# A two-block transformer kernel on eight cores: the modulation vectors summed on VectorE alone, in two sums

**Profiler page.** How to read it: one execution, slowest core, us unless ns; L and a number is a source line. 1 busy time by engine, 2 the same in 40 slices (tenths; PEclk the granted TensorE clock), 3 DMA queues, 4 the chain that set the end, 5 groups by cost and what they waited for, 6 DMA issues and landing times. The chain is left out here.

```text
span 2014.5 us, 23919 instructions; the slowest of 8 cores (1987.7 to 2014.5 us)
## 1 busy us (share of the span) xinstructions
PE 1760.8 (87%) x9345; PEld 1272.0 (63%) x9345; DVE 1133.8 (56%) x2079; ACT 696.5 (35%) x1141; POOL 108.5 (5%) x132
## 2 busy tenths in 40 slices
PE   6999999999999999999999899999979955544444
PEld 5877777787777877777778687777745431121111
DVE  5565476586877676466577576863143510074333
ACT  4333445354344442444545334542132110011101
POOL 0000000000000000000000000001000010014321
PEclk7999999999999999999999888899978976665555
DMA  5874367767886794457677975425899999989997
GB/s 191 293 263 168 125 237 247 260 229 256 289 294 259 245 342 171 158 177 256 225 251 240 305 274 218 185 87 173 302 336 340 342 337 344 340 231 292 344 333 286
DMA packets 74816, 515.87 MB, mean 256 GB/s; under 512 B 8688, under 2 KB 9088, under 8 KB 14544
## 3 DMA queue, kind: packets, MB, share of 16 engines
q1 hardware_dynamic: 59696, 422.44, 59.5%
q0 software_dynamic: 15008, 91.91, 14.5%
HBM read 511.95 MB, written 2.36 MB: 255 GB/s over the span
## 5 line engine op out<-in xcount | busy, mean ns | idle before, releaser
L2216 DVE TENSOR_TENSOR pool_r<-pool,pool_r 128x1024 fp32r<-128x1024 f32 x352 | 414.7, 1220 | 160.0 <-ACT pool_r L1744 157.1
L1744 ACT CAST pool_r<-pool 128x1024 fp32r<-128x1024 f32 x352 | 351.4, 1051 | 298.0 <-DMA pool<-in_stream_dram 287.2
L307 PE MATMUL ps<-pool_r,h_r 128*128 128x512 f32 x1056 | 437.3, 414 | 9.2 <-DVE pool_r L2216 7.8
L308 PE MATMUL ps<-pool_r,h_r 128*128 128x512 f32 x1056 | 419.5, 397 | 0.0
L309 PE MATMUL ps<-pool_r,act_r 128*128 128x512 f32 x1024 | 405.8, 396 | 0.0
L307 PEld LDWEIGHTS ps<-pool_r,h_r 128*128 128x128 f32 x1056 | 203.4, 193 | 85.3 <-issue 39.7
L308 PEld LDWEIGHTS ps<-pool_r,h_r 128*128 128x128 f32 x1056 | 203.6, 193 | 40.0 <-issue 1.5
L309 PEld LDWEIGHTS ps<-pool_r,act_r 128*128 128x128 f32 x1024 | 196.1, 192 | 42.8
L364 DVE SCALAR_TENSOR_TENSOR wsmall<-pool,cols,wsmall 128x512 f32<-128x512 f32 x240 | 180.2, 751 | 31.0 <-DMA pool<-in_stream_dram 24.2
L1404 PE MATMUL ps<-pool,z 128*32 128x512 f32 x800 | 128.4, 749 | 57.6 <-DMA pool<-in_stream_dram 54.0
L309 PE MATMUL ps<-pool_r,z_r 128*128 128x512 f32 x352 | 141.1, 401 | 0.0
(11 more groups left out here) (498 smaller groups left out, 2335.8 us busy)
## 6 DMA issues: line engine op xcount, KB each, us to landing
pool<-in_stream_dram SPq DMA_DIRECT2D x400, 1024.0 KB, 7.5
r<-in_w_ple_dram POOLq DMA_DIRECT2D x8, 512.0 KB, 8.8
act<-in_w_uq_dram POOLq DMA_DIRECT2D x6, 576.0 KB, 11.1
act<-in_w_ukv_dram POOLq DMA_DIRECT2D x4, 768.0 KB, 10.9
act<-in_x_dram SPq DMA_DIRECT2D x4, 512.0 KB, 11.4
act<-in_x_dram POOLq DMA_DIRECT2D x4, 512.0 KB, 8.2
first_layer<-act POOLq DMA_DIRECT2D x1, 2048.0 KB, 15.0
act<-first_layer POOLq DMA_DIRECT2D x4, 512.0 KB, 10.2
```

The source lines that it names most:

```text
L307: pe.matmul(out, lhs[0], rhs[0], start=start, stop=False)
L308: pe.matmul(out, lhs[0], rhs[1], start=False, stop=False)
L1744: sc.copy(pool_r[:, RAW + w % HIGH, :], pool_f[:, i % RAW, :]).then_inc(half_high, 1)
L2216: dve.tensor_tensor(pool_r[:, i % RAW, :], pool_f[:, i % RAW, :], pool_r[:, RAW + w % HIGH, :], ALU.subtract).then_inc(half_low, 1)
```

**Timings so far.**

| what | value |
|---|---|
| median of 3 runs | 2003.74 us (1999.96 to 2122.82) |
| the profiled execution | 2016.33 us, span 2014.5 us |
| PE busy | 1760.8 us (87%) |
| DVE busy | 1133.8 us (56%) |
| ACT busy | 696.5 us (35%) |
| DMA | mean 256 GB/s |

**Computes.**

```python
D_MODEL, SEQ, DEPTH, ADA_CHUNKS = 2048, 256, 2, 6

def first_block(x, ...):
    for i in range(DEPTH):
        z = rms_norm(h, norm_g[i]) @ w_in[i]
        ...                                    # three mixers: mla, dsa (top-k), diff
        h = h + mixed @ w_o[i]
        h = h + (p[i] @ w_ple[i]) * jax.nn.sigmoid(h @ w_pg[i])
    return rms_norm(h, final_g)

def _layer(x, ctx, c, c_ctx, ..., w_ada, b_ada, ...):      # second block
    sh1, sc1, gt1, sh2, sc2, gt2 = jnp.split((jax.nn.silu(c) @ w_ada + b_ada)[:, None, :], ADA_CHUNKS, axis=-1)
    csh1, csc1, cgt1, csh2, csc2, cgt2 = jnp.split(jax.nn.silu(c_ctx) @ w_ada + b_ada, ADA_CHUNKS, axis=-1)
    ... _modulate(x, norm1_g, sh1, sc1) @ w_in ...
    ... _modulate(ctx, norm1_g, csh1, csc1) @ w_in ...
    x = x + gt1 * _merge(...)
    x = x + gt2 * _peer(_modulate(x, norm2_g, sh2, sc2), ...)
```

**Change tried.** The eight chunks with two vectors are now also summed on VectorE, as two sums (`mod_rows`, `other_rows`), one for each vector; each block is multiplied twice. Their slots are spread anew, 22 to 47 instead of 28 to 47. The other 16 chunks use the same two sums for even and odd blocks and add them at the end. An operation waits only for the one ahead in its own sum. The second sum lies in what were two of the six high cells, so that four are left. The products on TensorE, ScalarE's copies and the clearing of `mod_rows` go; the turning of a chunk with two vectors takes eight matmuls of one column instead of four of two columns.

```diff
-ADA_SLOTS = ((1, 2, 3, 5), (7, 8, 10, 11), (14, 15, 17, 18), (28, 29, 31, 32), (34, 35, 36, 37), (39, 40, 41, 42), (44, 45, 46, 47),
+ADA_SLOTS = ((1, 2, 3, 5), (7, 8, 10, 11), (14, 15, 17, 18), (22, 24, 26, 28), (30, 32, 33, 35), (37, 38, 40, 41), (43, 44, 46, 47),
              (50, 52, 54, 56), (60, 61, 63, 64), (67, 68, 70, 71), (74, 75, 77, 78), (80, 81, 82, 83))
...
-RAW, HIGH = 10, 6
+RAW, HIGH = 10, 4
...
+        other_rows = pool_f[:, RAW + HIGH, 0:CHUNK]
...
-        def ada_pe(pe, a, j):
-
-            if a >= 1 and j == 0:
-                pe.wait_ge(ada_rows, a)
-                pe.wait_ge(ada_done, a)
-            for q in range(PIECE_KT):
-                i = A_AT[a, j, q // 2]
-                if q % 2 == 0:
-                    pe.wait_ge(raw_full[i % RAW // 2], 16 * (i // RAW + 1))
-                k = PIECE_KT * j + q
-                mm = pe.matmul(ps[32 * q:32 * q + 2, 7, :], cols[:, C_SILU + 2 * k:C_SILU + 2 * k + 2],
-                               pool_f[:, i % RAW, q % 2 * CHUNK:(q % 2 + 1) * CHUNK], start=(j == 0), stop=(j == 3), tile_position=(0, 32 * q))
-                if q % 2:
-                    mm.then_inc(half_done["pe"], 1)
...
-                w, by = pool_f[:, i % RAW, q % 2 * CHUNK:(q % 2 + 1) * CHUNK], col(C_SILU + 2 * (PIECE_KT * j + q))
-                if j == 0 and q == 0:
-                    s = dve.tensor_scalar(mod_rows, w, by, None, ALU.mult)
-                else:
-                    s = dve.scalar_tensor_tensor(mod_rows, w, by, mod_rows, ALU.mult, ALU.add)
-                if q % 2 == 0:
-                    chain(dve, "dve", s)
-                else:
-                    s.then_inc(half_done["dve"], 1)
-                    dve.wait_ge(half_done["dve"], RING_DONE[i][1])
+                w = pool_f[:, i % RAW, q % 2 * CHUNK:(q % 2 + 1) * CHUNK]
+                for r in range(2) if ada_both(a) else (q % 2,):
+                    k = 2 * (PIECE_KT * j + q) + (r if ada_both(a) else 0)
+                    rows, by = (mod_rows, other_rows)[r], col(C_SILU + k)
+                    if j == 0 and q < (1 if ada_both(a) else 2):
+                        s = dve.tensor_scalar(rows, w, by, None, ALU.mult)
+                    else:
+                        dve.wait_ge(*sum_step[r])
+                        s = dve.scalar_tensor_tensor(rows, w, by, rows, ALU.mult, ALU.add)
+                    if q % 2 and r:
+                        s.then_inc(half_done["dve"], 1)
+                        sum_step[r] = (half_done["dve"], RING_DONE[i][1])
+                    else:
+                        s.then_inc(dve_step, 1)
+                        n_step["dve"] += 1
+                        sum_step[r] = (dve_step, n_step["dve"])
             if j == PIECES - 1:
+                if not ada_both(a):
+                    dve.wait_ge(*sum_step[0])
+                    dve.wait_ge(*sum_step[1])
+                    dve.tensor_tensor(mod_rows, mod_rows, other_rows, ALU.add)
                 dve.drain().then_inc(ada_rows, 1)
...
                 if ada_both(a):
-                    mm = pe.matmul(ps[:, 7, 2 * b:2 * b + 2], mod_rows[:, b * P:(b + 1) * P], sel16[:, 0:2], start=True, stop=True)
+                    for r, rows in enumerate((mod_rows, other_rows)):
+                        mm = pe.matmul(ps[:, 7, 2 * b + r:2 * b + r + 1], rows[:, b * P:(b + 1) * P], ones[:, 0:1], start=True, stop=True)
...
-        def ada_act(sc, a):
-            sc.wait_ge(half_done["pe"], RING_DONE[A_AT[a, 3, 1]][1])
-            if a >= 1:
-                sc.wait_ge(ada_turned, a)
-            for q in range(4):
-                c = sc.copy(mod_rows[32 * q:32 * q + 2, :], ps[32 * q:32 * q + 2, 7, :])
-            c.then_inc(ada_rows, 1)
...
-                                if q in slots:
-                                    if q == 28 and slots[0] == 28:
+                                if q == slots[-1] + 1:
+                                    if a0 == 3:
                                         pe.wait_ge(rel_made, 6 * (l + 1))
-                                    for j_, slot in enumerate(slots):
-                                        if slot == q and ada_both(a):
-                                            ada_pe(pe, a, j_)
-                                elif q == slots[-1] + 1:
...
-                                    if slot == q and not ada_both(a0):
+                                    if slot == q:
                                         ada_sum(dve, ADA_LAYER * l + a0, j_)
```

More of the change, by code:

```diff
@@ L168, in layer_order @@
                     for half in range(2) if slot == q else ():
[L169 to L172, removed]
-                        else:
-                            n_dve += 1
-                            done[a_at[a, part, half]] = ("dve", n_dve)
+                        n_dve += 1
+                        done[a_at[l * ADA_LAYER + n, part, half]] = ("dve", n_dve)
     assert len(done) == len(halves)
@@ L192, in left_by @@
         return RING_DONE[max(i for i in range(len(RING)) if i % RAW == cell)]
-    return RING_DONE[W_HALF[max(w for w in range(RING_SPLIT) if w % HIGH == cell - RAW)]]
+    if cell < RAW + HIGH:
+        return RING_DONE[W_HALF[max(w for w in range(RING_SPLIT) if w % HIGH == cell - RAW)]]
+    return None
 def build_program(nc, t):
@@ L210, in two_views @@
             return plain, sb(name + "_r", shape, F32R)
-        pool_f, pool_r = two_views("pool", [P, RAW + HIGH, HALF])
+        pool_f, pool_r = two_views("pool", [P, 4 * PIECES, HALF])
         ring, ring_r = (v[:, 0:2 * PIECES, :].rearrange("p (b i) n -> p b (i n)", i=2) for v in (pool_f, pool_r))
@@ L272, in build_program @@
         n_step = {"act": 0, "dve": 0, "pool": 0}
+        sum_step = [None, None]
         step_sem = {"act": act_step, "dve": dve_step, "pool": pool_step}
@@ L314, in key_piece, with wait_left @@
             return (j % 2, 1 + j // 2) if m else (j, 0)
+        def wait_left(eng, cell):
+            left = left_by(cell)
+            if left:
+                eng.wait_ge(half_done[left[0]], left[1])
+            else:
+                eng.wait_ge(ada_turned, ADA_L)
         def split_act(sc, m, j):
@@ L321, in split_act @@
                 if m == 0:
-                    who, count = left_by(2 * PIECES + 2 * b + i)
-                    sc.wait_ge(half_done[who], count)
+                    wait_left(sc, 2 * PIECES + 2 * b + i)
                 sc.copy(high[:, b, half], ring[:, b, half]).then_inc(half_high, 1)
@@ L876, in load_key @@
                     for i in range(2):
-                        who, count = left_by(2 * b + i)
-                        sp.wait_ge(half_done[who], count)
+                        wait_left(sp, 2 * b + i)
                 sp.dma_start(ring[:, b, :], t["stream"][KEYS0 + m, j]).then_inc(piece_full[b], 16)
@@ L1978, in side @@
                                 high_of_ctx(C_TURN_AT.index(q - 2))
-                        for a0, slots in enumerate(ADA_SLOTS):
-                            if q == slots[-1] + 2 and ada_both(a0):
-                                ada_act(sc, ADA_LAYER * l + a0)
                     sc.wait_ge(consts, 16 * 3)
@@ L2592, in side @@
                                 ada_dve(dve, ADA_LAYER * l + a0)
-                    dve.memset(mod_rows, 0.0)
                     for half in range(2):
```

**Forecast.** TensorE bounds both layers; VectorE would become the limit in the attention stretches. Best possible +16 us per layer, +28 with kept waits, +56 in both: 2004 + 56 = 2060, lowered to 2055 us for partly made-up delays; range 2003 to 2105.

**Outcome.** The kernel now needs 2.9% more time.

The changed kernel took 2064.66 us (median of 4 runs, 2063.47 to 2066.83) against 2004.6 us before: a ratio of 1.0289, 95% interval 1.025 to 1.0329. It is 60 us slower.

The account below looks back on a forecast made before the run.

Parts of the forecast that it names:

- TensorE sets the time, and VectorE becomes the limit in the attention stretches: Attention stretches of both layers: TensorE, busy all 197.00 us, would need 185; VectorE would need 213 and set the time.
- The added volume: Attention stretches: 32 pieces of eight operations at 0.67 us, 86 us more VectorE work per layer, 126.61 becoming 213 us.
- What TensorE gives up: Double chunks: 32 pieces of about 1.0 us leave TensorE, 8 us of turning return; net 25 us, 12 per layer.
- Waits that stay on VectorE: Attention stretches: 10 to 15 us of waits for exponentials and attention results kept, so about 225 us, +28 per layer.
- Four high cells let VectorE's bursts reach TensorE more often: Buffer of rounded halves: VectorE runs two pieces ahead instead of three; given no term of its own.
- its 17.2 us of waiting for rounded halves: VectorE's wait for ScalarE's rounded halves in the kernel before, taken to show it reached the high-cell limit.
- The way to the other side: Added sums fit into VectorE's 70 idle us per stretch and shorter unchained operations; TensorE's 25 us come off: 1979 us.

**Why the prediction was right.**

The main cause of the 60 us is the volume of work on VectorE in the attention stretches. Eight operations on each of 16 pieces per layer raised its busy time in weight slots 20 to 52 from 151 to 231 us. TensorE, which had been busy for all 241.9 us of that stretch, waited for VectorE's splits and attention inputs, and the stretch took 269.6 us in the first layer and 271.7 in the second: 57.5 us together, where 56 had been forecast. With half of these operations left out, and all else as changed, the stretches took 234 us and the kernel 1996.19 us.

The direction, the mechanism and the time came out as forecast. Two terms of the sum were off in opposite ways, so that the total is closer than its parts: some luck is in that.

- **TensorE sets the time, and VectorE becomes the limit in the attention stretches.** Right. The forecast was made for the slots that had taken 197 us, all of them busy on TensorE. After the change the same slots took 224.7 us in the first layer, with VectorE busy for 203.97 us and TensorE idle for 27.7.
- **The added volume: 8 operations at 0.67 us, 86 us per layer, 213 us of VectorE work in these slots.** The price of one was right, the volume somewhat high. The spacing was 0.66 us; with every operation waiting for the one ahead it was 0.78 and the kernel took 2093.59 us, 29 more. But VectorE's work rose by 80 us in slots 20 to 52, and in the slots of the forecast to 203.97 us (198.86 in the second layer), 9 to 14 us under the 213. The first piece is summed just before these slots begin, and the first operation of each sum only multiplies, at 0.40 us instead of 0.66. The Trainium skill, VectorE: DVE Perf Modes, "The DRAIN you can't avoid", says that a semaphore after each operation costs nothing extra against one after the last. Here every operation sets one in both kernels; the 0.12 us per operation are those of waiting for the forerunner, so no run here tests that statement.
- **What TensorE gives up: about 1.0 us a piece, 12 us per layer net of the turning.** Right. With its products cut to 32 of 512 columns the kernel before lost 12.8 us per stretch, and those short products still took 0.24 us each time; the turning grew from 0.95 to 1.71 us. In the changed kernel none of it is seen at the end of these stretches, since TensorE is not the limit there.
- **Waits that stay on VectorE: 10 to 15 us per stretch, for ScalarE's exponentials and TensorE's attention results.** Too low, and the source only partly right. In the 224.7 us VectorE was idle for 224.7 - 203.97 = 20.7 us, in the second layer for 25.5. Of the 20.7 us 6.5 were for the exponentials and 0.7 for attention results. The largest wait, 9.2 us, was one the prediction did not name: the first operation of a new chunk overwrites the sums, so it waits until TensorE has turned the old ones, one slot further on. This term and the volume cancel: 213 + 12 had been forecast, 204.0 + 20.7 was measured, and both give 225.
- **Four high cells let VectorE's bursts reach TensorE more often; its 17.2 us of waiting for rounded halves show that it had reached the limit of six.** This argument carried no number, and it fell. The kernel before with four cells instead of six took 2004.07 us (ratio 1.0008, 0.999 to 1.0026) with TensorE busy throughout; the changed kernel with five took 2060.86 us, its stretches 269.3 us. The reading of the 17.2 us was wrong too. In the kernel before ScalarE, which fills the high cells, waited 27.3 us in the same window for raw halves to arrive and never for a high cell to come free. In the changed kernel it did wait for high cells, 19.9 us in slots 20 to 52 of the first layer, and only 5.1 us with five of them, but the stretch stayed at 269.3 us: rounded halves were ready, and VectorE was late with them.
- **The way to the other side, the sums fitting into VectorE's 70 idle us.** It did not happen. The idle total misleads: with the sums packed into slots 28 to 47 instead of 22 to 47, the same 231 us of VectorE work stretched slots 20 to 52 to 285.6 us in place of 269.6. VectorE can use idle time only in the slots in which it falls; a piece puts 5.3 us into one slot of 6 to 9 us, behind 2.4 us of splits and the slot's side work.

Outside these stretches nothing was won or lost that the change explains: before slot 20 the difference is 0.3 us, after the last slot 0.9 us, and what lies between differs as much from core to core of one execution.

**What to carry to other kernels.**

When work moves from an engine that is full to one that is half idle, add it up for the stretch it falls into, at the spacing of consecutive operations, and compare with what the full engine needs there: the larger sum sets the stretch, plus the round trips that remain. Here 33 us left TensorE and some 160 us arrived on VectorE, because VectorE had to repeat for each vector what one set of matmuls had done for both. A producer's wait prices a smaller buffer only where it is followed back to that buffer: here VectorE waited for ScalarE, ScalarE for a transfer, and the transfer for another buffer, the raw cells.

**What the runs showed of the hardware.**

TensorE's granted clock fell where it waited for VectorE. In the changed kernel, core 0:

```profile
295.00:300.00 5.00, 4.33 (x20) 3.25 (x18) 5.00 (x9) 1.62 (x2) 0.00 (x0) 1.00 0.79 315
300.00:305.00 5.00, 0.16 (x1) 0.16 (x1) 4.75 (x14) 0.47 (x1) 0.00 (x0) 0.78 0.85 264
305.00:308.00 3.00, 3.00 (x8) 2.32 (x9) 2.90 (x10) 0.00 (x0) 0.00 (x0) 0.50 0.76 259
...
310.00:315.00 5.00, 5.00 (x30) 4.28 (x29) 5.00 (x8) 1.27 (x4) 0.00 (x0) 1.00 0.19 39
```

After some 4.8 us with almost no matmul the clock stands at 0.50, the lower of its two levels (1.2 GHz), while 8 matmuls run in 3 us; a little later 30 run in 5 us at full clock. The Trainium skill, TensorE: Matmul & The Clock Gate, "Part 1", describes such a fall after idle time, and the trace agrees. This is also why TensorE is still busy for 241.9 us in slots 20 to 52 of the changed kernel though it has less to do: the mean granted clock was 0.95 there against 1.00 before. With half of the sums left out, and the same matmuls on TensorE, its busy time in these slots was 228.3 us at a clock of 1.00. So its waiting cost TensorE some 13.6 us of slower matmuls besides the 27.7 us of standing idle; that the stretch grew by the same 27.7 us over the kernel before is a coincidence. How much of the 13.6 us lengthened the stretch is not shown. VectorE, the limit, was busy through the spells printed here (4.75 of 5 and 2.90 of 3 us), which speaks for less than the whole.
